# Two-stream expert layer: token rows by indirect DMA, scatter tables compared in place

### What is the reference?

```python
def expert_choice_ffn(h, w_router, w_gate, w_up, w_down):
    cap = EC_CAPACITY_FACTOR * n // N_EXPERTS          # 64 for x, 32 for the context
    aff = jax.nn.softmax(h @ w_router, axis=-1)
    g, idx = lax.top_k(aff.transpose(0, 2, 1), cap)    # per expert: gates and tokens
    xs = h[idx]                                        # gather
    y = (silu(xs @ w_gate) * (xs @ w_up)) @ w_down     # per expert, weights 1024 x 1024
    y = y * g[..., None]
    return zeros.at[idx].add(y)                        # scatter
```

### Which lines change?

Only the first layer's expert stage (`i == 0`) is changed. GpSimd stores the token-major rows to DRAM and gathers each expert's rows from there with an indirect DMA, two experts ahead, by an index that VectorE's MAX_INDEX gives. The gates and token numbers are transposed once for all experts. The scatter tables are written where they are used, by one compare-and-multiply of a row of token numbers (`TOKENS`) with the token of each partition and its gate.

```diff
+        if i == 0:
+            b.add((i, "idx"))
+            for s in sets:
+                b.add((i, "first", "XT", s))
+            b.loop(); r.loop()
+            for e in range(2):
+                r.add((i, e, "w"), 12)
+                for m, s in (("G", "x"), ("G", "c"), ("U", "x"), ("U", "c"), ("T", "x"), ("XT", "x"), ("T", "c")):
+                    b.add((i, e, m, s))
+                if e == 0:
+                    for s in sets:
+                        b.add((i, "S", s), DC)
+                for m, s in (("Y", "x"), ("Y", "c"), ("XT", "c")):
+                    b.add((i, e, m, s))
+            b.end(NE // 2); r.end(NE // 2)
+            for s in sets:
+                b.add((i, "lastS", s), DC)
+            continue
...
-    k["iota"] = np.broadcast_to(np.arange(CAPX, dtype=np.float32), (P, CAPX)).copy()
+    part = np.stack([np.arange(P) // SET[s]["n"] for s in ("x", "c")], 1).astype(np.float32)
+    k["iota"] = np.concatenate([np.broadcast_to(np.arange(CAPX, dtype=np.float32), (P, CAPX)), part], 1)
+    k["tokens"] = np.broadcast_to(np.arange(T, dtype=np.float32), (P, T)).copy()
...
+            for k in range(AC):
+                s = "x" if k < TC else "c"
+                for j in range(2):
+                    pool.wait_ge(*me.read((0, "ht"), 2 * k + j))
+                pool.dma_start(by_token(h_rows[s], s)[:, k - SET[s]["t0"], :], HTOK[:, k, :])\
+                    .then_inc(S["rows_stored"], 16)
+            pool.wait_ge(*me.next("idx_ready"))
+            pool.dma_start(TOKENS, I["tokens"]).then_inc(S["tokens_loaded"], 16)
+            pool.wait_ge(S["rows_stored"], 16 * AC)
+            def gather(e):
+                for j, s in enumerate(SETS[0]):
+                    if e == 2:
+                        pool.wait_ge(*me.full((0, "first", "XT", s)))
+                    if e > 2:
+                        me.it = (e - 3) // 2
+                        pool.wait_ge(*me.full((0, (e - 3) % 2, "XT", s)))
+                        me.it = None
+                    col = min(e, NE - 1)
+                    pool.indirect_dma_start(F["XG" + s][e % 2], None, h_rows[s],
+                                            bass.IndirectOffsetOnAxis(ap=IDX[:, j, col:col + 1], axis=0))\
+                        .then_inc(S[f"gathered_{s}{e % 2}"], 16)
+            gather(0)
+            gather(1)
+            for e in range(NE):
+                if e + 2 <= NE:
+                    gather(e + 2)
...
+                    def across(e, what, s, dst):
+                        act.wait_ge(*me.full((i, e, what, s)))
+                        b = me.bank((i, e, what, s))
+                        act.activation(dst, b[:, 0:SET[s]["w"]], ACT.Copy).then_inc(me.freed((i, e, what, s)), 1)
+                    for s in sets:
+                        across("first", "XT", s, F["XS" + s][0])
+                    with act.Fori(0, NE // 2) as it:
+                        me.begin(it, {})
+                        for e in range(2):
+                            for s in sets:
+                                act.wait_ge(*me.full((i, e, "G", s)))
+                                b = me.bank((i, e, "G", s))
+                                act.activation(F["SG" + s][0], b[:, 0:SET[s]["w"]], ACT.Silu).then_inc(
+                                    me.freed((i, e, "G", s)), 1)
+                            across(e, "T", "x", F["ATx"][0])
+                            across(e, "XT", "x", F["XSx"][1 - e])
+                            across(e, "T", "c", F["ATc"][0])
+                            for s in sets:
+                                act.wait_ge(*me.full((i, e, "Y", s)))
+                                b = me.bank((i, e, "Y", s))
+                                w, n = SET[s]["w"], SET[s]["n"]
+                                for q in range(SET[s]["parts"]):
+                                    r = slice(q * n, q * n + n)
+                                    last = act.activation(F["Y" + s][(q + e) % 2][r, :], b[r, 0:w], ACT.Copy)
+                                last.then_inc(me.freed((i, e, "Y", s)), 1)
+                            across(e, "XT", "c", F["XSc"][1 - e])
+                        me.end(NE // 2)
+                    continue
...
+                    v.tensor_tensor(LG[:, 0:na, :], LG[:, 0:na, :], bc(2), ALU.mult).then_inc(S["aff_ready"], 1)
+                    for j, s in enumerate(sets):
+                        o = SET[s]
+                        a0, n, cap = o["at"], o["tok"], o["n"]
+                        aff = AT[:, a0:a0 + n]
+                        dve.wait_ge(*me.full((i, "aT"), j))
+                        b = me.bank((i, "aT"), j)
+                        v.tensor_copy(aff, b[0:NE, 0:n]).then_inc(me.freed((i, "aT"), j), 1)
+                        dve.wait_ge(*me.read((i, "aT"), j))
+                        for r in range(cap // 8):
+                            c0 = j * CAPX + 8 * r
+                            top = TOPV[:, c0:c0 + 8]
+                            v.max(top, aff).then_inc(me.stepped(), 1)
+                            dve.wait_ge(*me.steps())
+                            v.max_index(TOPI[:, c0:c0 + 8], top, aff).then_inc(me.stepped(), 1)
+                            dve.wait_ge(*me.steps())
+                            if r < cap // 8 - 1:
+                                v.match_replace(aff, top, aff, -1.0).then_inc(me.stepped(), 1)
+                                dve.wait_ge(*me.steps())
+                        for k, src in ((0, TOPI), (2, TOPV)):
+                            last = v.tensor_copy(TOPR[:, k + j, :].rearrange("p (q c) -> p q c", c=cap),
+                                                 src[:, j * CAPX:j * CAPX + cap].unsqueeze(1)
+                                                 .to_broadcast([NE, o["parts"], cap]))
+                        last.then_inc(S["a_ready"], 1)
+                    dve.wait_ge(*me.full((i, "idx")))
+                    b = me.bank((i, "idx"))
+                    for j, s in enumerate(sets):
+                        v.tensor_scalar(IDX[:, j, :], b[:, j * NE:(j + 1) * NE], float(SET[s]["parts"]),
+                                        iota[:, CAPX + j:CAPX + j + 1], ALU.mult, ALU.add).then_inc(me.stepped(), 1)
+                    v.tensor_copy(TOK, b[:, 0:2 * NE].rearrange("p (a e) -> p a e", a=2)).then_inc(me.stepped(), 1)
+                    v.tensor_copy(GATE, b[:, 2 * NE:4 * NE].rearrange("p (a e) -> p a e", a=2)).then_inc(
+                        me.freed((i, "idx")), 1)
+                    dve.wait_ge(*me.read((i, "idx")))
+                    dve.wait_ge(*me.steps())
+                    dve.sem_inc(S["idx_ready"], 1)
+                    for s in sets:
+                        for buf in F["Y" + s] + F["PT" + s]:
+                            v.memset(buf, 0.0).then_inc(S["pt_ready"], 1)
+                    dve.wait_ge(S["tokens_loaded"], 16)
+                    with dve.Fori(0, NE // 2) as it:
+                        me.begin(it, {})
+                        for e in range(2):
+                            for s in sets:
+                                dve.wait_ge(*me.read((i, e, "G", s)))
+                                dve.wait_ge(*me.full((i, e, "U", s)))
+                                b = me.bank((i, e, "U", s))
+                                v.tensor_tensor(F["ACT" + s][0], b[:, 0:SET[s]["w"]], F["SG" + s][0], ALU.mult)\
+                                    .then_inc(me.freed((i, e, "U", s)), 1)
+                            if e == 0:
+                                for j, s in enumerate(sets):
+                                    for c in range(DC):
+                                        add_back((i, "S", s), c, c, mod2[:, i, j, 5, :], s)
+                            for j, s in enumerate(sets):
+                                n, w = SET[s]["n"], SET[s]["tok"]
+                                for q in range(SET[s]["parts"]):
+                                    r = slice(q * n, q * n + n)
+                                    col = bass.ds(it * 2 + e, 1)
+                                    last = v.tensor_scalar(pt(s, (q + e) % 2)[r, :], TOKENS[r, 0:w], TOK[r, j, col],
+                                                           GATE[r, j, col], ALU.is_equal, ALU.mult)
+                                last.then_inc(S["pt_ready"], 1)
+                        me.end(NE // 2)
+                    for j, s in enumerate(sets):
+                        for c in range(DC):
+                            add_back((i, "lastS", s), c, c, mod2[:, i, j, 5, :], s)
+                    continue
...
+                    for bank_free, count in me.free((i, "idx")):
+                        pe.wait_ge(bank_free, count)
+                    b = me.bank((i, "idx"))
+                    for k in range(4):
+                        last = nc.tensor.transpose(b[:, k * NE:(k + 1) * NE], TOPR[:, k, :], ident[0:NE, 0:NE])
+                    last.then_inc(me.fills((i, "idx")), 1)
```

(109 more changed lines are left out.)

### What did one profiled run look like?

How to read it: one execution, slowest core, us unless ns; L and a number is a source line. 1 busy time by engine, 2 the same in 40 slices (tenths; PEclk the granted TensorE clock), 3 DMA queues, 4 the chain that set the end, 5 groups by cost and what they waited for, 6 DMA issues and landing times.

```text
span 3121.9 us, 31322 instructions
## 1 busy us (share of the span) xinstructions
PE 2923.2 (94%) x12678; PEld 1334.4 (43%) x12678; DVE 1136.9 (36%) x2090; ACT 491.8 (16%) x1034; POOL 17.3 (1%) x33
## 2 busy tenths in 40 slices
PE   7999899999999989989699999999999988999998
PEld 3543444434444445655344444444445533333333
DVE  6435520177741042761522222222246432222122
ACT  2121220010000031150311111111131420111011
POOL 1000000000000000000000000000000000000000
PEclk9899999999999999999899999999999999999999
DMA  7414202345664210101077677876721016999998
GB/s 283 150 41 142 72 25 81 109 154 218 233 240 157 74 41 34 68 14 41 14 270 279 272 274 304 321 271 269 273 76 54 27 54 275 387 392 370 393 390 319
DMA packets 196374, 582.25 MB, mean 187 GB/s; under 512 B 10784, under 2 KB 76960, under 8 KB 187088
## 3 DMA queue, kind: packets, MB, share of 16 engines
q1 hardware_dynamic: 193776, 574.52, 48.4%
q0 software_dynamic: 1920, 6.06, 0.6%
q10 hardware_dynamic: 608, 0.71, 0.1%
HBM read 579.14 MB, written 2.12 MB: 186 GB/s over the span
## 4 chain that ended last, share of the span: by engine, by line
PE 85%; DMA 6%; DVE 5%; ACT 2%; issue 1%; DVEq 0%; SPq 0%
PE ps L1389 82%; DMA ring<-in_w_up 6%; PE ps L1835 1%; ACT W L685 1%; DVE stat L1031 1%; DVE inv L916 1%; PE ps L1395 1%; DVE W L1293 0%; DVE W L1291 0%; DVE W L1342 0%; ACT W L698 0%; DVE W L1195 0%; DMA ring<-in_w_in 0%; PE ps L1497 0%; DVE stat L1029 0%
## 5 line engine op out<-in xcount | busy, mean ns | idle before, releaser
L1389 PE MATMUL ps<-ring,W 128*64 128x512 f32 (+2 forms) x6240 | 896.5, 489 | 36.9 <-DMA ring<-in_w_up 21.5
L1389 PE MATMUL ps<-HT,ring 128*128 128x512 f32 (+1 forms) x2128 | 860.1, 566 | 24.7 <-ACT HT L673 21.1
L1389 PEld LDWEIGHTS ps<-HT,ring 128*128 128x128 f32 x2128 | 406.3, 191 | 474.4 <-issue 461.7
L1389 PEld LDWEIGHTS ps<-ring,W 128*64 128x64 f32 (+2 forms) x6240 | 329.6, 124 | 577.4 <-issue 452.6
L1389 PE MATMUL ps<-W 128*64 128x512 f32 (+9 forms) x1784 | 495.2, 524 | 34.1 <-ACT W L698 20.3
L1389 PEld LDWEIGHTS ps<-W 128*64 128x64 f32 (+4 forms) x1784 | 211.7, 161 | 282.8 <-issue 262.9
L1389 PE MATMUL ps<-W,ring 128*128 128x512 f32 (+2 forms) x736 | 322.2, 597 | 10.2 <-DMA ring<-in_w_in 5.3
L1150 DVE SCALAR_TENSOR_TENSOR XC<-ps,mod,XC 128x512 f32<-128x512 f32 (+1 forms) x256 | 164.9, 665 | 358.1 <-PE ps L1389 344.2
L872 DVE CUSTOM_DVE_ANT_0 prods<-ring,cond,pcol 128x1024 f32<-128x1024 f32 x208 | 266.9, 1283 | 28.9 <-DMA ring<-in_ada_w 13.3
L1389 PEld LDWEIGHTS ps<-W,ring 128*128 128x128 f32 (+2 forms) x736 | 136.1, 186 | 193.4 <-issue 190.3
L1361 DVE TENSOR_TENSOR W<-ps,W 128x512 f32<-128x512 f32 (+1 forms) x48 | 28.9, 603 | 463.4 <-PE ps L1389 463.4
(11 more groups left out here) (173 smaller groups left out, 1377.5 us busy)
## 6 DMA issues: line engine op xcount, KB each, us to landing
ring<-in_w_gate SPq DMA_DIRECT2D x139, 1024.0 KB, 7.7
ring<-in_w_up SPq DMA_DIRECT2D x139, 1024.0 KB, 8.3
ring<-in_w_down SPq DMA_DIRECT2D x139, 1024.0 KB, 9.1
ring<-in_ada_w SPq DMA_DIRECT2D x48, 1024.0 KB, 8.1
ring<-in_w_in SPq DMA_DIRECT2D x30, 1024.0 KB, 7.4
ring<-in_w_ada_rest SPq DMA_DIRECT2D x16, 1024.0 KB, 6.4
ring<-in_w_ada_first SPq DMA_DIRECT2D x8, 1024.0 KB, 10.9
ring<-in_w_out SPq DMA_DIRECT2D x8, 1024.0 KB, 4.9
```

The lines of the kernel that those rows point to most:

```text
L1389: ins = nc.tensor.matmul(o, l, r, start=start, stop=stop)
```

### How fast was the old version?

| what | value |
| --- | --- |
| median of the runs | 3123.56 us |
| profiled execution, own time | 3123.71 us |
| its span | 3121.9 us |
| TensorE busy (share of span) | 2923.2 us (94%) |
| VectorE / ScalarE / GpSimd busy | 1136.9 / 491.8 / 17.3 us |
| share of TensorE in the chain that ended last | 85% |
| in 1700 to 1800 us (first expert layer's loop): TensorE / VectorE / ScalarE busy | 99.38 / 24.04 / 13.09 us |
| same stretch: DMA busy share, rate | 0.76, 296 GB/s |
| in 2700 to 2800 us (second expert layer's loop): TensorE busy, DMA share, rate | 91.43 us, 0.99, 396 GB/s |

### Did it help?

The kernel now needs 3.0% less time.

The changed kernel took 3033.01 us (median of 4 runs, 3025.40 to 3035.59) against 3123.45 us: ratio 0.9704, 95% interval 0.9685 to 0.9724, or 90.4 us less. The profiled execution took 3035.59 us, its span is 3033.8 us.

The account below looks back on a forecast made before the run. The prediction took TensorE to bound the first expert layer's loop, busy 99.38 of 100 us, and summed 3123.6 - 90 + 8 + 2 = about 3043 us, range 3029 to 3066.

Parts of the forecast that it names:

- TensorE's work, 90 us less: First expert layer's loop: one-hot gather and scatter-table transposes leave TensorE, 5.6 us an expert, 90 us for the 16.
- VectorE's removed work lay in parallel and counts for nothing: Expert loop: VectorE loses the selection and two copies that followed, which lay in parallel, so no gain was counted.
- Earlier demand for weight tiles gives 8 us back: Expert loop: w_down and next w_gate tiles are wanted sooner, costing half a microsecond an expert, 8 us in all.
- Ahead of the loop, 2 us more: Before the loop: index searches and first gathers come, rank arithmetic, selection and gather go; net 0 to plus 4 us.
- The way to the other side, late gathers or weights held up by 5.6 us or more an expert: Expert loop: indirect gathers land late or delay weights; at 6 us each, about 3132 us; slower was given 0.05.

### Why was the prediction right, and where a term was off?

The forecast was 3043 us in a range of 3029 to 3066; the time was 3033.0 us. Direction, the main mechanism and the range held. The gain was 90.4 us where 80.4 had been summed, and the difference comes mainly from two terms that were wrong.

**Main cause.** TensorE bounded the first expert layer's loop: in the loop stage (from its first product to the first reciprocal behind it) it was busy for 722.5 of 733.7 us before and for 635.9 of 642.1 us after (640.2 us in a repeat). The change took the one-hot gather matmuls and the transposes of the scatter tables from it. With the gather matmuls alone put back as dummies that nobody reads, the kernel took 3109.2 us, and the loop stage grew by 73.6 to 75.5 us. With the table transposes put back too it took 3116.3 us, 0.2% under the kernel before (ratio 0.9979, 95% interval 0.9964 to 0.9993).

The chain of waits shows where the 91.6 us of the loop stage come from. Here it is for one pair of experts without a tile wait, from its scatter and Y to the next pair's, before and then in the repeat of the changed kernel (start us, us, what; the second row holds G and U of one expert, before with the gather matmuls):

```profile
1850.07 20.37 PE ps L1389 x128
1871.25 25.80 PE ps L1389 x224
1938.26 20.37 PE ps L1389 x128
```
```profile
1650.82 20.37 PE ps L1559 x128
1671.56 21.22 PE ps L1559 x192
1727.61 20.37 PE ps L1559 x128
```

A pair takes 88.19 us before and 76.79 after, 11.4 us less: 9.2 for the gather, 1.8 for the transposes, 0.4 for a gap ahead of Y. Eight pairs make 91.2 us. At the end of the loop the wait ahead of the last scatter fell from 3.2 to 1.6 us, and 2.9 us more went because that scatter now runs at the full clock. Against it stand 2.9 us of lower clock at the first product, and 1.0 us of tile waits of matmuls (3.0 us before, 4.0 after). The sum is 91.8 us. It is read from the traces; the runs with work put back bear out its largest term.

- *TensorE's work, 90 us less.* Nearly right: 5.6 us an expert had been read from the rows, 4.7 of it the gather. The chain shows 4.58 for the gather, as the dummies do, and 0.9 for the transposes, some 88 us in all.
- *VectorE's removed work lay in parallel and counts for nothing.* Right as to its load: with dummy work given back, more than the change had taken, the loop stage changed by 0.2 us. **But the step missed about 8 us** of waits of TensorE on the copies of other engines. In the kernel before, Y started 0.51 us late once a pair, as the activations that Y reads were transposed last and ScalarE still copied them (the profile names no releaser there; the copy is read from the timeline); 0.08 us of it are left. The last scatter stood 3.2 us behind VectorE's copy of a scatter table and then ran at a lower clock. Together 3.5, 1.6 and 2.9 us. With all of TensorE's work given back the stage was still 9.8 us shorter than before, which fits; no run isolated these waits.
- *Earlier demand for weight tiles gives 8 us back.* **This term was wrong in size: about 1 us.** It took 13.2 us of waits for w_up tiles as time that TensorE loses, but these were waits of weight loads, nearly all hidden behind matmuls: those waited 3.0 us for tiles before, and 4.0 us (2.7 in the repeat) after. The waits of the loads for w_gate did grow, from 0.9 to 10.3 us. The transposes put back made them vanish, and the stage then grew by 8.2 us where the chain had 10.4 us of work more. With weight tiles half as large no matmul waited for a tile, and the stage fell by 3.6 to 5.5 us only.
- *Ahead of the loop, 2 us more.* The loop began at the same time, 1554.3 us: the index searches and gathers took what rank arithmetic, selection and gather matmul had taken. The cost came just behind, in TensorE's clock, as the last section shows, and was 2.9 us.
- *The way to the other side, late gathers or weights held up by 5.6 us or more an expert.* It did not come about: the gathers landed 5.6 and 6.8 us after issue, and without those in the loop the stage was 1.0 us shorter in all. They are issued two experts ahead of their use, some 77 us, where the forecast had 38. The Trainium skill, DMA: Bandwidth & Descriptors, "Issuing engines are not separate DMA queues", says that transfers of any issuing engine interleave on the same 16 engines. The trace agrees: from 1600 to 2100 us the queue of the gathers took 2.6% of these engines' time, beside 84.5% for the weights.

That the time came within 10 us of the forecast is no proof of the two smaller terms: both erred the same way, one by about 7 us and the other by about 8, and clock and the part behind the loop took some of it back. By stage 91.6 us were gained in the loop, none ahead of it, and 3.6 us lost behind it, where no code differs. That part took 833.8 us before and 832.2 to 839.0 us in the seven profiles of the changed kernel and its variants, so 3.6 us is no more than they differ among themselves; what moves it was not tried.

### To carry to other kernels

Where one engine is busy 99% of a loop, price a change by that engine's rows. Then look in its waits for places where the removed work, or its order, made it stand behind a copy: those are gained too. A wait of a weight load is not a loss until the matmul's own wait shows it: 20 us of the one were worth 4 to 5 us. Price removed instructions by the chain of waits and not by their busy time alone: six transposes in a run of their own took 0.81 us, and 0.65 us when joined to two others.

### What did the runs show of the hardware?

TensorE's clock behind a gap. Before, the gather matmuls (6.51 us) ran in the gap ahead of the first product. Now TensorE stands 5.36 us there, does six transposes (1.61 us) and stands 1.03 us more. Busy time by engine from the first product to 1570 us (the third figure from the end is the granted clock), before and after:

```profile
1554.37:1570.00 15.63, 15.63 (x120) 5.81 (x120) 0.54 (x4) 1.68 (x3) 0.00 (x0) 1.00 0.39 132
```
```profile
1554.32:1570.00 15.68, 15.68 (x108) 5.65 (x110) 0.00 (x0) 1.72 (x3) 0.94 (x1) 0.82 0.31 107
```

The granted clock is a mean of 0.82 instead of 1.00, so part of this stretch ran at 1.2 GHz and not at 2.4. The matmuls up to the first wait for a tile took 11.85 us in the chain of waits instead of 9.00.

The same showed at the other end of the loop. Before, TensorE stood 3.2 us ahead of the last scatter, and the stretch from there to the reciprocal took 20.7 us at a mean granted clock of 0.86. In the changed kernel it stood 1.6 us, and the stretch took 17.8 us at 1.00:

```profile
2178.59:2196.41 17.82, 17.82 (x53) 9.22 (x54) 9.92 (x17) 9.37 (x18) 0.00 (x0) 1.00 0.55 174
```

Executions also differ early: in the profiles with a granted clock of 0.99 in the first 300 us the loop began at 1545.6 to 1546.9 us, in those with 0.95 at 1554.0 to 1554.9 us. Between the two profiled executions of the changed kernel this is 8.7 of 10.5 us. What sets that clock was not tried.

An index search cost about as much as a MAX8 on the same row. The eight on 16x512 took 0.67 us each and 0.08 for their value load, against 0.68 for MAX8; the four on 16x256 took 0.41 and 0.08, against 0.42.
